# Second turn's rows by one gather of whole rows and TensorE transposes; early slot products in place of fillers; first biases loaded sooner

## What was changed

The slot products of tiles 0 and 1 stand where the six fillers stood, and that of tile 2 where tile 0's stood. The one-hots of the last tile get a place outside `gate_area`, so the load into `gate_area` waits for the first three tiles only. The second turn's token numbers are taken from the slot sums directly, before they are spread; one indirect DMA gathers whole rows, one to a partition, and eight TensorE transposes, placed ahead of the last pair of the first turn's fc1, bring them into PSUM, from where ScalarE and VectorE copy a half each into `xT`. The third turn's gather waits for all tables. The loads of the first `b_e1` and `b_e2` are issued ahead of the last router steps on ScalarE.

```diff
+        idx_table = P1[:, 0:1].bitcast(U32)
+        last_place_oh, last_iter_oh = (cut(rest, Y_AT + TOPK * P * n, TOPK, P) for n in range(2))
+        def one_hots(n):
+            if n < TOPK * (NT - 1):
+                return place_oh[:, n, :], iter_oh[:, n, :]
+            return last_place_oh[:, n - TOPK * (NT - 1), :], last_iter_oh[:, n - TOPK * (NT - 1), :]
...
@@ sync engine
             load_first_pair(2)
-            sp.wait_ge(slots_done, 1)
+            sp.wait_ge(early_slots, 1)
             load_first_pair(1)
...
@@ gpsimd
             pool.wait_ge(tables_ready, 1)
-            gather_rows(x_table[:, NB:2 * NB])
-            pool.wait_ge(tables_ready, 2)
+            pool.indirect_dma_start(out=xg, out_offset=None, in_=x1_dram,
+                                    in_offset=bass.IndirectOffsetOnAxis(ap=idx_table[:, 0:1], axis=0),
+                                    bounds_check=S - 1, oob_is_err=False).then_inc(xg_landed, 16)
+            pool.wait_ge(tables_ready, 3)
...
@@ scalar
+            act.wait_ge(bias_zeroed, 1)
+            load_b1(0)
+            load_b2(0)
             act.wait_ge(x_tr, 1)
             act.activation(first_xT[:, 0:KD // 2].rearrange("p c b t -> p (c b t)"), ps[:, 2, :], ACT.Copy).then_inc(xT_ready, 1)
...
-            act.wait_ge(bias_zeroed, 1)
-            load_b1(0)
-            load_b2(0)
+            act.wait_ge(second_tr, 1)
+            act.activation(xT[:, 0:KD // 2].rearrange("p c b t -> p c t b"), ps[:, 2, :].rearrange("p (c t b) -> p c t b", t=TB, b=NB), ACT.Copy).then_inc(second_half, 1)
             act.wait_ge(b1_spread, 1)
...
@@ vector
             dve.wait_ge(slots_done, 1)
+            nc.vector.tensor_scalar(idx_table, ps[:, 0, 1:2], 1.0 / TOPK, NO_TOKEN / TOPK - 0.375, ALU.mult, ALU.add).then_inc(tables_ready, 1)
             nc.vector.tensor_scalar(slots_f, ps[:, 0, 0:N_ITER], float(NO_TOKEN), None, ALU.add).then_inc(slots_read, 1)
             dve.wait_ge(spread_done, 1)
...
-            step(nc.vector.tensor_scalar(xtv[:, :, 1:2], spread_of[:, :, 1:2], 1.0 / TOPK, -0.375, ALU.mult, ALU.add))
-            nc.vector.tensor_scalar(x_table[:, NB:2 * NB], x_table[:, NB:2 * NB], float(CG), quarter[:, 0:1], ALU.mult, ALU.add).then_inc(tables_ready, 1)
-            step(nc.vector.tensor_scalar(xtv[:, :, 2:N_ITER], spread_of[:, :, 2:N_ITER], 1.0 / TOPK, -0.375, ALU.mult, ALU.add))
-            step(nc.vector.tensor_scalar(x_table[:, 2 * NB:], x_table[:, 2 * NB:], float(CG), quarter[:, 0:1], ALU.mult, ALU.add))
+            step(nc.vector.tensor_scalar(xtv, ps[:, 1, :].rearrange("p (b n) -> p b n", b=NB), 1.0 / TOPK, -0.375, ALU.mult, ALU.add))
+            nc.vector.tensor_scalar(x_table, x_table, float(CG), quarter[:, 0:1], ALU.mult, ALU.add).then_inc(tables_ready, 1)
...
+            def take_second_x():
+
+                dve.wait_ge(second_tr, 1)
+                nc.vector.tensor_copy(xT[:, KD // 2:KD].rearrange("p c b t -> p c t b"), ps[:, 3, :].rearrange("p (c t b) -> p c t b", t=TB, b=NB)).then_inc(xT_turned, 1)
...
             spread_b1(1)
-            turn_x(2, first=True)
+            take_second_x()
             swiglu(1, first=True)
@@ tensor
             first_tokens(0, 0, KD)
             first_tokens(1, 0, KD)
+            slots(0)
+            slots(1)
             pe.wait_ge(wo_read, 2 * NT)
-            keep_clock(6)
             x1_transposes(NT - 1)
             first_tokens(2, 0, KD // 2)
             router_logits(NT - 1)
             first_tokens(2, KD // 2, KD)
-            slots(0)
+            slots(2).then_inc(early_slots, 1)
             ranks(NT - 1)
...
+            def second_transposes():
+
+                pe.wait_ge(xg_landed, 16)
+                rows = xg.rearrange("p (n a) -> p n a", a=KD)
+                for k in range(KD):
+                    last = nc.tensor.transpose(ps[:, 2 + k // 4, P * (k % 4):P * (k % 4 + 1)], rows[:, :, k], ident[:])
+                last.then_inc(second_tr, 1)
...
-            slots(1)
-            slots(2)
             pe.wait_ge(rank_read, NT)
             pe.wait_ge(xT_ready, 1)
             pe.wait_ge(xT_half, 1)
             fc1_rows(1, first_blocks, 2 * FIRST_ORDER[0], first=True)
             slots(NT - 1).then_inc(slots_done, 1)
             spread_slots()
-            for k in FIRST_ORDER[1:]:
-                fc1_rows(1, first_blocks, 2 * k, first=True)
+            fc1_rows(1, first_blocks, 2 * FIRST_ORDER[1], first=True)
+            fc1_rows(1, first_blocks, 2 * FIRST_ORDER[2], first=True)
+            second_transposes()
+            fc1_rows(1, first_blocks, 2 * FIRST_ORDER[3], first=True)
+            pe.wait_ge(second_half, 1)
             with pe.Fori(1, n_it) as it:
```

More of the change, by code:

```diff
@@ L362, in build_program @@
         first_ranked = sem("first_ranked")
+        early_slots = sem("early_slots")
+        second_tr = sem("second_tr")
+        second_half = sem("second_half")
         picked = sem("picked")
@@ L855, in _, with load_b1, load_b2 @@
                     act.wait_ge(logits_done, i - 1)
-                act.activation(x1T[i % 2], ps[:, 0:2, :].rearrange("p b (c t) -> p (b c) t", t=P), ACT.Copy).then_inc(x1T_ready, 1)
+                b = 4 if i == NT - 1 else 0
+                act.activation(x1T[i % 2], ps[:, b:b + 2, :].rearrange("p b (c t) -> p (b c) t", t=P), ACT.Copy).then_inc(x1T_ready, 1)
+            def load_b1(e):
+                act.dma_start(b1_raw[0:P:TB, :],
+                              A["b_e1"][0, bass.ds(e, 1), :].rearrange("a (g n) -> (a g) n", g=CG)).then_inc(b1_landed, 16)
+            def load_b2(e):
+                act.dma_start(b2_raw[0:P:TB, :],
+                              A["b_e2"][0, bass.ds(e, 1), :].rearrange("a (g n) -> (a g) n", g=CG)).then_inc(b2_landed, 16)
+            act.wait_ge(bias_zeroed, 1)
+            load_b1(0)
+            load_b2(0)
             act.wait_ge(x_tr, 1)
@@ L1139, in places @@
                 for n in range(TOPK * i, TOPK * (i + 1)):
-                    nc.vector.tensor_scalar(place_oh[:, n, :], iota_row, place[:, n:n + 1], None, ALU.is_equal).then_inc(pos_ready, 1)
-                    nc.vector.tensor_scalar(iter_oh[:, n, :], iota_row, itern[:, n:n + 1], slot_id[:, n:n + 1], ALU.is_equal, ALU.mult).then_inc(pos_ready, 1)
+                    at_place, at_iter = one_hots(n)
+                    nc.vector.tensor_scalar(at_place, iota_row, place[:, n:n + 1], None, ALU.is_equal).then_inc(pos_ready, 1)
+                    nc.vector.tensor_scalar(at_iter, iota_row, itern[:, n:n + 1], slot_id[:, n:n + 1], ALU.is_equal, ALU.mult).then_inc(pos_ready, 1)
             def layer_norm_1(i):
@@ L1184, in _ @@
             xtv = x_table.rearrange("p (n b) -> p b n", b=NB)
-            spread_of = ps[:, 1, :].rearrange("p (b n) -> p b n", b=NB)
-            step(nc.vector.tensor_scalar(xtv[:, :, 1:2], spread_of[:, :, 1:2], 1.0 / TOPK, -0.375, ALU.mult, ALU.add))
-            nc.vector.tensor_scalar(x_table[:, NB:2 * NB], x_table[:, NB:2 * NB], float(CG), quarter[:, 0:1], ALU.mult, ALU.add).then_inc(tables_ready, 1)
-            step(nc.vector.tensor_scalar(xtv[:, :, 2:N_ITER], spread_of[:, :, 2:N_ITER], 1.0 / TOPK, -0.375, ALU.mult, ALU.add))
-            step(nc.vector.tensor_scalar(x_table[:, 2 * NB:], x_table[:, 2 * NB:], float(CG), quarter[:, 0:1], ALU.mult, ALU.add))
+            step(nc.vector.tensor_scalar(xtv, ps[:, 1, :].rearrange("p (b n) -> p b n", b=NB), 1.0 / TOPK, -0.375, ALU.mult, ALU.add))
+            nc.vector.tensor_scalar(x_table, x_table, float(CG), quarter[:, 0:1], ALU.mult, ALU.add).then_inc(tables_ready, 1)
             nc.vector.tensor_scalar(slot_table.rearrange("p (n b) -> p b n", b=NB), ps[:, 1, :].rearrange("p (b n) -> p b n", b=NB),
@@ L1236, in swiglu, with turn_x @@
                 nc.vector.tensor_tensor(aS, lS, sS, ALU.mult).then_inc(act_ready, 1)
[L1238 to L1242, removed]
+            def take_second_x():
+                dve.wait_ge(second_tr, 1)
+                nc.vector.tensor_copy(xT[:, KD // 2:KD].rearrange("p c b t -> p c t b"), ps[:, 3, :].rearrange("p (c t b) -> p c t b", t=TB, b=NB)).then_inc(xT_turned, 1)
+            def turn_x(it1):
+                dve.wait_ge(w1_used, it1 * PAIRS - PAIRS)
+                dve.wait_ge(xg_landed, it1 * (16 * NB) + (16 - 32 * NB))
                 nc.vector.memset(stat[:, 70:71], 0.0)
@@ L1573, in x1_transposes @@
                 for k in range(KD):
-                    last = nc.tensor.transpose(ps[:, k // 4, P * (k % 4):P * (k % 4 + 1)], X0v[:, i, P * k:P * (k + 1)], ident[:])
+                    last = nc.tensor.transpose(ps[:, b + k // 4, P * (k % 4):P * (k % 4 + 1)], X0v[:, i, P * k:P * (k + 1)], ident[:])
                 last.then_inc(x1_tr, 1)
@@ L1597, in slots @@
                     pe.wait_ge(pos_ready, 2 * n + 2)
-                    last = mm(ps[:, 0, 0:N_ITER], place_oh[:, n, :], iter_oh[:, n, :], start=(n == 0), stop=(n == TOPK * NT - 1))
+                    at_place, at_iter = one_hots(n)
```

(4 more changed lines are left out.)

## What the kernel has to compute

```python
def moe_ffn(x, w_router, b_router, w_e1, b_e1, w_e2, b_e2):
    ...
    logits = (xt @ w_router + b_router).astype(jnp.float32)
    top_val, top_idx = lax.top_k(logits, TOP_K)              # TOP_K = 4 of 32 experts
    gate = jax.nn.softmax(top_val, axis=-1).astype(x.dtype)
    ...
    def expert_block(args):
        xb, e = args
        hb = xb @ w_e1[e] + b_e1[e]                          # (rows, 1024) @ (1024, 2048)
        return clamped_swiglu(hb) @ w_e2[e] + b_e2[e]        # (rows, 1024) @ (1024, 1024)
    ...
    y = jnp.zeros((T, D), x.dtype).at[row_tok].add(y_rows * row_gate[:, None])
```

## Where the time went without the edit

| what | value |
|---|---|
| timed, median of 3 | 1608.56 us |
| profiled execution, its own time | 1609.12 us |
| its span | 1607.4 us |
| PE busy | 1444.0 us (90%) |
| DVE busy | 604.8 us (38%) |
| POOL busy | 327.9 us (20%) |
| ACT busy | 140.8 us (9%) |
| read from device memory | 469.08 MB |
| chain that ended last | PE 63%, DMA 24%, issue 7%, DVE 4% |

### One profiled run, no edit

How to read it: one execution, slowest core, us unless ns; L and a number is a source line. 1 busy time by engine, 2 the same in 40 slices (tenths; PEclk the granted TensorE clock), 3 DMA queues, 4 the chain that set the end, 5 groups by cost and what they waited for, 6 DMA issues and landing times.

```text
span 1607.4 us, 28994 instructions
## 1 busy us (share of the span) xinstructions
PE 1444.0 (90%) x12042; PEld 639.5 (40%) x12043; DVE 604.8 (38%) x1074; ACT 140.8 (9%) x232; POOL 327.9 (20%) x387
## 2 busy tenths in 40 slices
PE   7999999999999989899983898898689899999986
PEld 6744444444444643333331333233223333434332
DVE  5033344210002754533430554334334433434455
ACT  4011232110000001000000000000000000000001
POOL 1060000000000023332330433223323322323210
PEclk9999999999999999999997899999999999999999
DMA  5522200163216269999999799999999999999986
GB/s 189 177 83 69 65 1 0 46 196 77 61 46 274 81 251 398 422 421 424 421 417 422 324 421 421 422 423 423 422 423 424 420 423 424 425 395 412 423 372 263
DMA packets 99256, 474.13 MB, mean 295 GB/s; under 512 B 18084, under 2 KB 63916, under 8 KB 74264
## 3 DMA queue, kind: packets, MB, share of 16 engines
q1 hardware_dynamic: 82592, 453.48, 70.0%
q0 software_dynamic: 12128, 16.64, 2.9%
q10 hardware_dynamic: 4504, 3.57, 0.7%
HBM read 469.08 MB, written 20.99 MB: 305 GB/s over the span
## 4 chain that ended last, share of the span: by engine, by line
PE 63%; DMA 24%; issue 7%; DVE 4%; ACT 1%; SPq 1%; DVEq 0%; POOL 0%; POOLq 0%
DMA big<-in_w_e 22%; PE ps L1656 20%; PE ps L1682 11%; PE ps L1508 7%; PE ps L1429 5%; PE ps L1538 3%; PE ps L1566 3%; PE ps L1390 3%; PE ps L1522 3%; PE ps L1516 1%; PE ps L1457 1%; PE ps L1475 1%; DMA X<-in_x 1%; DMA big<-expert_rows 1%; PE ps L1582 0%
## 5 line engine op out<-in xcount | busy, mean ns | idle before, releaser
L1656 PE MATMUL ps<-big,rest 128*32 128x512 f32 x5024 | 567.7, 605 | 103.2 <-DMA big<-in_w_e 53.1
L1656 PEld LDWEIGHTS ps<-big,rest 128*32 128x32 f32 x5024 | 162.4, 111 | 494.9 <-issue 494.7
L1682 PE MATMUL ps<-big,rest 128*32 128x256 f32 x5120 | 292.1, 380 | 21.5 <-DMA big<-in_w_e 20.1
L1682 PEld LDWEIGHTS ps<-big,rest 128*32 128x32 f32 x5120 | 171.5, 110 | 151.8 <-issue 37.1
L1244 DVE STREAM_TRANSPOSE rest<-rest 128x1024 f32<-128x1024 f32 x31 | 64.2, 2072 | 392.8 <-PE ps L1656 384.5
L665 POOL DMA_INDIRECT rest<-x_rows,idx x120 | 148.2, 1235 | 56.9 <-issue 30.5
L686 POOL DMA_INDIRECT expert_rows<-rest,slot x124 | 123.4, 995 | 55.7 <-issue 28.4
L868 ACT ACTIVATE rest<-rest 128x1024 f32<-128x1024 f32 x32 | 33.9, 1061 | 917.3 <-DVE rest L1226 854.0
L673 POOL COPY idx<-P 128x4 uint32 (+1 forms) x30 | 5.6, 187 | 470.4 <-DVE rest L1244 470.4
L1429 PE MATMUL ps<-big,rest 128*128 128x512 f32 x192 | 82.8, 592 | 2.8 <-ACT big L744 2.8
L1252 DVE STREAM_TRANSPOSE rest<-rest 128x1024 f32<-128x1024 f32 x32 | 65.9, 2058 | 0.1
(11 more groups left out here) (262 smaller groups left out, 1035.4 us busy)
## 6 DMA issues: line engine op xcount, KB each, us to landing
big<-in_w_e SPq DMA_DIRECT2D x189, 2048.0 KB, 25.0
rest<-in_w_in SPq DMA_DIRECT2D x14, 1024.0 KB, 5.2
big<-expert_rows SPq DMA_DIRECT2D x4, 2048.0 KB, 16.5
gate_area<-in_w_in SPq DMA_DIRECT2D x8, 512.0 KB, 5.5
rest<-in_w_in SPq DMA_DIRECT2D x8, 512.0 KB, 4.7
big<-in_w_out SPq DMA_DIRECT2D x1, 4096.0 KB, 13.0
X<-in_x SPq DMA_DIRECT2D x4, 512.0 KB, 9.7
gate_area<-in_w_branch_mlstm SPq DMA_DIRECT2D x4, 512.0 KB, 6.4
```

The source lines that it names most:

```text
L1656: last = mm(ps[TB * g:TB * (g + 1), h0 + b, :], rows[:, k, b, :], w1, start=(k == 0), stop=(k == end))
L1682: last = mm(ps[TB * g:TB * (g + 1), 4 + b // 2, YW * (b % 2):YW * (b % 2 + 1)], acts[:, k, b, :], rows[:, k, YW * g:YW * (g + 1)], start=( ...
```

## Timing with the edit

About level: a run takes 0.2% less time than it did.

| | before | after |
|---|---|---|
| timed, median of 16 runs each | 1608.76 us (1604.96 to 1610.59) | 1604.9 us (1601.89 to 1608.65) |
| ratio, 95% interval | | 0.998 (0.9972 to 0.9987) |
| span of the profiled execution | 1607.4 us | 1605.3 us |
| first load of the steady weight stream | 603.93 us | 597.15 us |
| last weight load | 1537.67 us | 1533.98 us |

By the medians the kernel is 3.9 us faster, inside the stated range and 0.6 of the 6.5 us that were forecast; by the ratio it is 3.2 us (interval 2.1 to 4.5), half of them. Single runs of either kernel spread over some 6 to 7 us, and the profiled run of the kernel after (1607.07 us) is 2.2 us above its median.

The account below looks back on a forecast made before the run. The prediction took the weight stream to bound the 32 turns behind the router (DMA share 1.01 at 420 GB/s). Stream 7.5 us earlier, less about 1 us for the ln2 vectors, saves 6.5 us: 1602 us, range 1599 to 1606.5.

Parts of the forecast that it names:

- the steady weight stream starts earlier: Behind turn 2: its first pair of weights is used near 596 us, so the stream starts 7.5 us earlier.
- The clock term: Turn 2's 128 matmuls: 16.77 us against 14.56 at full clock, about 2.2 us put down to a clock of 0.88.
- the part given to the gather of whole rows and the TensorE transposes: Ahead of turn 2: single gather issued near 579 us, landing before 587; transposes take 1.1 us; turn 2 starts about 592.
- The sum: First fc1 near 573.4 us, then three pairs (10.9), spread (1.5) and transposes (1.1) bring turn 2 to about 592.
- The case named for the other side: Ahead of turn 2: gather lands only near 592 us, TensorE idles, clock falls, about 1612 us; slower was given 0.05.
- the end moves by as much as the stream starts earlier: Behind the router, 32 turns: the weight stream bounds them, so its earlier start passes wholly to the kernel's end.
- 1 us for the second norm's vectors: At the stream's start: ln2 vectors, issued 5.5 us ahead of it before, now overlap it; about 1 us taken off.

## Review

### Why the prediction was right in direction and too high in size

**The main cause of the gain.** The slot products of the first three token tiles now run early, and the last tile's one-hots lie elsewhere, so the load into `gate_area` (2 MB) is issued at 569.03 us instead of 579.68. The DMA queues are then emptier when the second turn's rows are gathered. Two waits of TensorE ahead of turn 2, 1.04 us for that load and 4.31 us for the rows, are gone, and with turn 2 the weight stream starts earlier. With this part alone, and rows and biases brought as before, the kernel took 1604.44 us (ratio 0.9967, the kernel before beside it 1609.15); with everything but this part it took 1611.77 us (ratio 1.0019).

**Right: the steady weight stream starts earlier, by about what was forecast.** The forecast had its first load 7.5 us earlier (its own times, 603.93 and near 596, give 7.9). It went at 597.15 us instead of 603.93, 6.8 us earlier, although that run was 1.2 us late ahead of the change; counted from a point ahead of the change it is 8.0. The clock term was right in kind: turn 2's 128 matmuls took 13.92 us instead of 16.77, 2.85 us less where 2.2 were put down.

**Wrong: the part given to the gather of whole rows and the TensorE transposes.** The sum led turn 2's start through them. With the old four gathers and VectorE's transpose put back the kernel took 1603.38 us, no slower. The transposes cost TensorE about 1 us: from the first fc1 to turn 2's it is 17.99 us with them and 17.00 without them and without the early biases. The early biases bought nothing: loaded late, the first one was there at 588.93 us. That the sum still met the start of the stream is in part luck: the move of the `gate_area` load, which it named only as a help to the single gather, did the work.

**The case named for the other side is real, but the early load takes it away.** A single gather held up behind the weight loads, an idle TensorE at the lower clock, and about 1612 us: with the load left late, just this was measured (10.82 us for the gather, 3.44 us idle, 1611.77 us).

**Wrong: that the end moves by as much as the stream starts earlier.** This step made the forecast too high. In the traces the first load of the stream went 6.8 us earlier, the last weight load 3.7 us and the end of the span 2.1 us; the timed median fell by 3.9. The forecast took off 1 us for the second norm's vectors and had no term for anything behind 622 us. The traces of six kernels, by what lies between the first load of the steady stream and the end:

| kernel | wait ahead of turn 4's fc1 | first to last load of the stream | last load to end of span |
|---|---|---|---|
| before | 4.28 us | 933.7 us | 69.7 us |
| the whole change | 12.35 us | 936.8 us | 71.3 us |
| the change, gate stores packed | 0.31 us | 934.1 us | 69.7 us |
| the change, rows by the old path | 9.36 us | 935.1 us | 72.0 us |
| early slot products alone | 10.98 us | 935.3 us | 71.0 us |
| all but the early slot products | 15.01 us | 935.6 us | 69.9 us |

Two waits that hang on tiny packets lie in the middle column. ScalarE's queue holds two stores of gates (1024 packets of 16 B) and later one load of 2048 packets of 4 B, and while the weight queue is full it gets one packet through for each weight packet (865 against 866 in 30 us). The bias behind them is late, and TensorE stands.

- The stores: the earlier stream meets them sooner, and the wait ahead of turn 4's fc1 grew from 4.28 to 12.35 us. With the stores packed in 64 B runs it was 0.31 us, and the kernel took 1602.93 us (ratio 0.9965, against 0.998 with the change as it is; these intervals overlap). The four traces with a wait over 9 us need 1.1 to 2.8 us more for the stream than the one with the packed stores. The wait doesn't slow the weight queue itself: by its packet records, from the 12th to the 50th MB after 560 us it took 94.67 and 94.64 us where TensorE waited 9.36 and 10.98 us, and 94.66 us where it waited 0.31. But TensorE comes out of the wait behind its weights. Its fc1 groups wait for weights again only from some 807 us on, with the stores packed already from 671 us, and ScalarE, which goes in step with the turns, issues the load of 4 B pieces later: at 797.31 and 797.30 us against 796.40.
- The load of 4 B pieces pins all that follows. From its issue to turn 11's fc1 it took 86.68 us before (801.98 to 888.66) and 86.85 us after (798.49 to 885.34), and to the last weight load 735.69 and 735.49 us. So the last weight load moves by what this issue moves: 3.5 us with the whole change, 4.7 us with the early slots alone, and 5.6 us with the stores packed.

With both kinds of small transfers packed, in the kernel before and in the kernel after alike, the change was worth 5.4 us by the medians (1600.63 against 1595.27 us) instead of 3.9; the intervals of the two gains overlap. In these two traces the stream's lead was 6.45 us at its first load and 5.34 us at the last weight load. The 1.1 us between fit the term put at 1 us for the second norm's vectors and other traffic that now overlaps the stream. No run took this traffic away alone.

**What stays open.** How much of the missing gain the wait ahead of turn 4 costs is argued from single traces, about 1 us in two of them, and the timed ratios don't separate these kernels. The trace of the whole change lost some 2 us more in a place of its own: from the 12th to the 50th MB it took 96.57 us (before 95.21), and from 660 to 690 us the weight queue moved 11.42 MB where it was 12.06 before. No reason was found, and this run was 2.2 us above the median. The end phase, from the last weight load to the end of the span, was 71.0 to 72.0 us in the three traces that have the early slot products and the tiny stores, and 69.7 to 69.9 us in the other three; what makes this difference is not known.

### What to carry to other kernels

When a small gather seems slow, look at what stands in the DMA queues beside it: running the slot products early, and with them a 2 MB load 10 us sooner, did all that a new gather and a new transpose path were meant to do, and the new path without it made the kernel slower. Before taking an earlier start of a stream as a gain at the end, look for the next wait that the stream itself lengthens; here small stores and loads on the queue that also brings the biases. Count packets, not bytes: 8 KB in 2048 pieces held a queue for as long as some 30 MB of weights took to pass (an estimate, 2048 x 12.62 MB / 866).

### What the runs showed of the hardware that was not expected

- A queue with tiny packets moves in step with a queue of large ones: 865 packets of 4 B beside 866 weight packets that carried 12.62 MB in 30 us.
- The wait this makes is nearly constant. From the issue of the 2048-packet load to the fc1 that waits behind it, six kernels that differed elsewhere took 86.35 to 86.85 us.
- Packing these transfers was worth more than the change: 1600.63 us for the kernel before with them packed, 7.7 us less than the 1608.33 us without. The gates land at wrong places there, so this is what a layout with larger pieces could be worth, not a finished kernel.
